# A decoder layer on one core: the x tile first in cross attention, the feed-forward's first norms made early, the smallest attention tile last

**Trace summary.** How to read it: one execution, slowest core, us unless ns; L and a number is a source line. 1 busy time by engine, 2 the same in 40 slices (tenths; PEclk the granted TensorE clock), 3 DMA queues, 4 the chain that set the end, 5 groups by cost and what they waited for, 6 DMA issues and landing times. The chain is left out here.

```text
span 1986.8 us, 26787 instructions
## 1 busy us (share of the span) xinstructions
PE 1798.6 (91%) x9824; PEld 1554.3 (78%) x9824; DVE 1026.7 (52%) x1898; ACT 843.7 (42%) x1708; POOL 200.3 (10%) x359
## 2 busy tenths in 40 slices
PE   5998878788899996899789978999999999999996
PEld 4897755577777876688478858999989899989996
DVE  3532538667778875464344325444445444464444
ACT  4320434356667765331255424433334433344443
POOL 0000522133333321100000000000000000000000
PEclk9999778968899997999789998999999999999998
DMA  5721433100000005130103102333334333344441
GB/s 171 236 97 39 140 100 120 57 1 1 1 1 1 1 1 209 56 144 1 64 14 135 43 32 96 127 127 127 127 127 159 127 127 127 127 159 142 154 136 60
DMA packets 110481, 184.55 MB, mean 93 GB/s; under 512 B 19125, under 2 KB 79493, under 8 KB 110304
## 3 DMA queue, kind: packets, MB, share of 16 engines
q1 hardware_dynamic: 99000, 158.22, 23.4%
q0 software_dynamic: 7536, 23.71, 3.5%
q10 hardware_dynamic: 3840, 1.23, 0.3%
HBM read 174.64 MB, written 12.73 MB: 94 GB/s over the span
## 5 line engine op out<-in xcount | busy, mean ns | idle before, releaser
L2770 DVE TENSOR_TENSOR mlp_dn_lo<-top_w_out_raw,mlp_dn_hi 128x1024 fp32r<-128x1024 f32 x96 | 117.6, 1225 | 299.3 <-ACT mlp_dn_hi L2693 299.3
L2610 PE MATMUL mlp_psU<-mlp_xT_hi,mlp_up_hi 128*128 128x384 f32 (+1 forms) x768 | 253.9, 331 | 5.3 <-DVE mlp_up_lo L2764 5.3
L2610 PE MATMUL mlp_psU<-mlp_xT_lo,mlp_up_hi 128*128 128x384 f32 (+1 forms) x768 | 252.1, 328 | 0.0
L2610 PE MATMUL mlp_psU<-mlp_xT_hi,mlp_up_lo 128*128 128x384 f32 (+1 forms) x768 | 252.0, 328 | 0.0
L2693 ACT CAST mlp_dn_hi<-top_w_out_raw 128x1024 fp32r<-128x1024 f32 x96 | 100.6, 1048 | 267.6 <-PE mlp_acc L2632 187.4
L2632 PE MATMUL mlp_acc<-mlp_dn_hi,mlp_h_hi 128*128 128x512 f32 x512 | 199.4, 389 | 0.0
L2632 PE MATMUL mlp_acc<-mlp_dn_hi,mlp_h_lo 128*128 128x512 f32 x512 | 199.2, 389 | 0.0
L2632 PE MATMUL mlp_acc<-mlp_dn_lo,mlp_h_hi 128*128 128x512 f32 x512 | 199.2, 389 | 0.0
L2610 PEld LDWEIGHTS mlp_psU<-mlp_xT_hi,mlp_up_hi 128*128 128x128 f32 x768 | 145.0, 189 | 9.4 <-issue 3.3
L2610 PEld LDWEIGHTS mlp_psU<-mlp_xT_lo,mlp_up_hi 128*128 128x128 f32 x768 | 145.1, 189 | 3.1
L2610 PEld LDWEIGHTS mlp_psU<-mlp_xT_hi,mlp_up_lo 128*128 128x128 f32 x768 | 145.0, 189 | 0.0
(11 more groups left out here) (415 smaller groups left out, 3982.2 us busy)
## 6 DMA issues: line engine op xcount, KB each, us to landing
top_w_out_raw<-in_w_up SPq DMA_DIRECT2D x48, 1024.0 KB
top_w_out_raw<-in_w_down SPq DMA_DIRECT2D x48, 1024.0 KB
cross_mem<-in_cache_mem_kv SPq DMA_DIRECT2D x8, 1024.0 KB, 5.0
qkv_w_raw<-in_w_in SPq DMA_DIRECT2D x8, 652.0 KB, 6.7
mem_w_raw<-in_w_mkv SPq DMA_DIRECT2D x8, 512.0 KB, 4.7
cmpin_raw<-in_cache_cmp_kv SPq DMA_DIRECT2D x32, 128.0 KB, 2.8
smp_sel<-in_cache_sel_kv SPq DMA_DIRECT2D x32, 128.0 KB
smp_sel<-in_cache_sel_kv POOLq DMA_DIRECT2D x32, 128.0 KB, 3.0
```

Source lines behind the costliest of these rows:

```text
L2610: m = nc.tensor.matmul(psU[n % 2][:, 0:w], a[:, u % 2, c, :], b[:, g % 2, c, 0:w], start=(c == 0 and n_pass == 0), stop=(c == KC - 1 and n ...
L2770: nc.vector.tensor_tensor(dn_lo[:, u % 2], dn_raw[:, k, a, :], dn_hi[:, u % 2].bitcast(F32), ALU.subtract).then_inc(s_dl, 1)
```

**Old kernel.**

| | us |
|---|---|
| time before, median of 3 runs (1976.99 to 1982.84) | 1977.76 |
| the profiled execution, its own time | 1988.42 |
| the profiled execution, its span | 1986.8 |
| TensorE busy (91% of the span) | 1798.6 |
| VectorE busy (52%) | 1026.7 |
| ScalarE busy (42%) | 843.7 |
| GpSimd busy (10%) | 200.3 |
| mean granted clock of TensorE | 0.934 of full |

**Reference program.**

```python
x = x + mix @ p['w_out']                      # mix: sparse attention and pooling
x = x + cross_attend(rms_norm(x, p['g_norm2']), mem_kv, p['w_mq'], p['w_mo'])
h = jax.nn.relu(rms_norm(x, p['g_norm3']) @ p['w_up'])
return x + (h * h) @ p['w_down']

def cross_attend(xn, mem_kv, w_mq, w_mo):     # 4 heads of 128, 256 memory tokens
    q = (xn @ w_mq).reshape(B, T, MEM_HEADS, MEM_HEAD_DIM)
    s = jnp.einsum('bthd,bmhd->bhtm', q, mem_kv[:, :, 0]) * (MEM_HEAD_DIM ** -0.5)
    pr = jax.nn.softmax(s, axis=-1)
    return jnp.einsum('bhtm,bmhd->bthd', pr, mem_kv[:, :, 1]).reshape(B, T, MEM_W) @ w_mo
```

**Change tried.** In prompt attention the tiles are taken in the order 1 to 7, then 0; tile 0's keys are still prepared first. In cross attention the x tile's transposes and query products come ahead of the transposes and the split of the prompt's memory, and the output weights are split between the first and second tile's work and not in iteration 0. Cross attention gets three squares, their roots and two scalings at its end, written to buffers that feed-forward then uses; the memory buffers of cross attention lie in the same space. The gain of the third norm is loaded there too.

```diff
@@ -1394,7 +1394,9 @@
 
     LAG = 2
     n_tiles = NT - 1
-    units = [(i, g) for i in range(n_tiles) for g in range(NG)]
+
+    order = list(range(1, n_tiles)) + [0]
+    units = [(i, g) for i in order for g in range(NG)]
 
     def key_blocks(u):
 
@@ -1410,14 +1412,16 @@
     def steps():
 
 
+        yield "prep", (0, 0)
         for s in range(3):
-            yield "prep", (0, s)
+            yield "prep", (order[0], s)
         for u in range(len(units) + 1):
             blocks = list(range(len(key_blocks(u - 1)))) if u else []
             prep = []
             if u < len(units):
                 i, g = units[u]
-                prep = [(i, 3), (i, 4)] if g == 0 else [(i + 1, s) for s in range(3) if i + 1 < n_tiles]
+                after = order[order.index(i) + 1:][:1]
+                prep = [(i, 3), (i, 4)] if g == 0 else [(k, s) for k in after for s in range(0 if k else 1, 3)]
 
             shares = [[], []] + [blocks[k * len(blocks) // 14:(k + 1) * len(blocks) // 14] for k in range(14)]
...
@@ -1510,8 +1514,13 @@
         s_od = ph.sem("output_drained")
         s_dve = ph.sem("vector_chain")
 
-        def prep_no(arg):
-            return 5 * arg[0] + arg[1]
+        preps = [arg for kind, arg in steps() if kind == "prep"]
+        prep_no = preps.index
+
+        def free_heads(room, k, n):
+
+            i_before = units[(n - 1) // HPG][0]
+            return n if 1 in (room, places(i_before, n - 1)[k]) else n - 1
 
...
@@ -1546,12 +1555,13 @@
                     nc.gpsimd.tensor_copy(q_dup[:, 1, :, :, 0:ROT], r).then_inc(s_qd, 1)
 
                 double_keys(0)
-                double_queries(0)
+                double_queries(order[0])
+                double_keys(order[0])
                 for kind, arg in steps():
-                    if kind == "prep" and arg[1] == 1 and arg[0] + 1 < n_tiles:
+                    if kind == "prep" and arg[1] == 1 and 0 < arg[0] < n_tiles - 1:
                         double_keys(arg[0] + 1)
-                    if kind == "prep" and arg[1] == 4 and arg[0] + 1 < n_tiles:
-                        double_queries(arg[0] + 1)
+                    if kind == "prep" and arg[1] == 4 and arg[0]:
+                        double_queries(order[order.index(arg[0]) + 1])
                     if kind == "scale":
...
-                        pe.wait_ge(s_ql, 5 * i + (3 if g == 0 else 5))
+                        pe.wait_ge(s_ql, prep_no((i, 2 if g == 0 else 4)) + 1)
                         a0, room, *_ = places(i, n)
                         if n >= room:
-                            pe.wait_ge(s_ea, n - room + 1)
+                            pe.wait_ge(s_ea, free_heads(room, 1, n))
...
-def cross_attention(nc, t, ident, o, x, raw, s_raw, mlp_loads):
+class MlpInputs:
+
+
+    FIRST = 3
+
+    def __init__(self, nc, shared, stat):
+        self.g_3 = shared[:, 0:DM]
+        self.junk = shared[:, DM:2 * DM]
+        self.xs = shared[:, 4 * DM:6 * DM].rearrange("p (k n) -> p k n", k=2)
+        self.stat = stat
+        self.s_g = nc.alloc_semaphore("mlp_gain_loaded")
+
+
+def cross_attention(nc, t, ident, o, x, raw, s_raw, mlp_loads, shared, mlp_in):
...
-        mem_p = ph.sb("mem_p", [P, n_kb, 2 * AW])
-        mem = ph.sb("mem", [P, MEM, n_kb, 2 * AW])
+        mem = shared[:, 0:4 * DM].rearrange("p (m k n) -> p m k n", m=MEM, k=n_kb)
+        mem_p = shared[:, 4 * DM:6 * DM].rearrange("p (k n) -> p k n", k=n_kb)
...
+                sp.wait_ge(s_so, DB - 1)
+                sp.dma_start(mlp_in.g_3, t["g_norm3"].broadcast_to([P, DM])).then_inc(mlp_in.s_g, 16)
...
@@ -2191,15 +2219,15 @@
                                                  pT_s[:, kb, h * DT:(h + 1) * DT], start=(kb == 0), stop=(kb == n_kb - 1))
                     m.then_inc(s_so, 1)
 
+                x_transposes(0)
+                q_products(0)
                 pe.wait_ge(s_pm, 16)
                 for kb in range(n_kb):
                     for h in range(MH):
                         m = nc.tensor.transpose(psT[kb][:, h, :], mem_p[:, kb, h * MD:(h + 1) * MD], ident[:, :])
                     m.then_inc(s_mt, 1)
+                q_transposes(0)
                 pe.wait_ge(s_mlo, 2)
-                x_transposes(0)
-                q_products(0)
-                q_transposes(0)
                 x_transposes(1)
                 q_products(1)
                 q_transposes(1)
...
@@ -2277,15 +2305,17 @@
                     nc.scalar.copy(oT_hi[:, :, 0:r], src).then_inc(s_oh, 1)
 
                 norm(0)
-                for kb in range(n_kb):
-                    act.wait_ge(s_mt, kb + 1)
-                    nc.scalar.copy(kT_hi[:, kb], psT[kb][:, :, :]).then_inc(s_mh, 1)
                 x_hi(0)
                 for c in range(KC):
                     weight_hi(c)
                 norm(1)
                 q_copy(0)
+                for kb in range(n_kb):
+                    act.wait_ge(s_mt, kb + 1)
+                    nc.scalar.copy(kT_hi[:, kb], psT[kb][:, :, :]).then_inc(s_mh, 1)
                 x_hi(1)
+                for c in range(KC, len(weights)):
+                    weight_hi(c)
                 q_copy(1)
                 norm(2)
                 q_hi(1)
...
-                    if j == 0:
-                        for c in range(KC, len(weights)):
-                            weight_hi(c)
...
@@ -2320,10 +2347,25 @@
                                          scale=scale, accum_out=sm_s[:, j % 2, 2:3]).then_inc(s_se, 1)
                     if j + 3 < NT:
                         x_hi(j + 3)
+
+                def first_squares(i):
+                    act.wait_ge(s_x, 2 * (i + 1))
+                    if i:
+                        act.wait_ge(s_fs, i)
+                    nc.scalar.activation(mlp_in.junk, x[:, i, :], ACT.Square,
+                                         accum_out=mlp_in.stat[:, 0, i, 0:1]).then_inc(s_fs, 1)
+
+                act.wait_ge(s_so, DB - 1)
+                first_squares(0)
                 act.wait_ge(s_spt, DB)
                 nc.scalar.copy(pT_s[:, :, :].rearrange("p k r -> p (k r)"), psH[:, 0:n_kb * R]).then_inc(s_spc, 1)
+                first_squares(1)
+                first_squares(2)
                 act.wait_ge(s_so, DB)
                 o_hi(i_s, r_s, out_s)
+                act.wait_ge(s_fm, 1)
+                nc.scalar.activation(mlp_in.stat[:, 0, 0:mlp_in.FIRST, 2], mlp_in.stat[:, 0, 0:mlp_in.FIRST, 1], ACT.Sqrt
+                                     ).then_inc(s_fr, 1)
 
             @block.vector
...
@@ -2382,16 +2424,16 @@
                     chain(nc.vector.reciprocal(st[:, 3:4], st[:, 2:3]))
                     nc.vector.tensor_scalar(prob_s[:, :], prob_s[:, :], st[:, 3:4], None, ALU.mult).then_inc(s_sp, 1)
 
+                norm(0)
+                x_lo(0)
                 dve.wait_ge(s_g, 16)
-                norm(0)
+                for c in range(KC):
+                    weight_lo(c)
+                norm(1)
                 for kb in range(n_kb):
                     dve.wait_ge(s_mh, kb + 1)
                     nc.vector.tensor_tensor(kT_lo[:, kb], psT[kb][:, :, :], kT_hi[:, kb].bitcast(F32),
                                             ALU.subtract).then_inc(s_mlo, 1)
-                x_lo(0)
-                for c in range(KC):
-                    weight_lo(c)
-                norm(1)
                 dve.wait_ge(s_z, 1)
                 dve.wait_ge(s_qt, 1)
...
@@ -2429,7 +2470,16 @@
                 sample_scale(DB - 1)
                 add_y(n_prompt - 1, 0)
                 add_y(n_prompt - 1, 1)
+                dve.wait_ge(s_fs, mlp_in.FIRST)
+                first = mlp_in.stat[:, 0, 0:mlp_in.FIRST]
+                nc.vector.tensor_scalar(first[:, :, 1], first[:, :, 0], 1.0 / DM, EPS, ALU.mult, ALU.add).then_inc(s_fm, 1)
                 o_lo(i_s, r_s, out_s)
+                dve.wait_ge(s_fr, 1)
+                chain(nc.vector.reciprocal(first[:, :, 3], first[:, :, 2]))
+                dve.wait_ge(mlp_in.s_g, 16)
+                dve.wait_ge(s_o, n_prompt)
+                for i in range(2):
+                    nc.vector.scalar_tensor_tensor(mlp_in.xs[:, i, :], x[:, i, :], first[:, i, 3:4], mlp_in.g_3, ALU.mult, ALU.mult)
                 add_y(i_s, 0)
                 add_y(i_s, 1)
...
                         g, i, h = arg
                         r = rows_of(i)
-                        pe.wait_ge(s_xn, i + 1)
+
+                        if i >= 2:
+                            pe.wait_ge(s_xn, i - 1)
                         for c in range(4):
...
                 for kind, arg, n in plan:
                     if kind == "norm":
-                        norm(0, arg)
-                        n_s += 1
+                        if arg >= mlp_in.FIRST:
+                            norm(0, arg)
+                            n_s += 1
...
-                dve.wait_ge(s_g, 16)
                 for kind, arg, n in plan:
                     if kind == "norm":
                         i = arg
+                        if i < 2:
```

(38 more changed lines are left out.)

**Outcome.** Faster: a run takes 1.0% less time than it did.

| | median us | runs | ratio to the kernel before | 95% interval |
|---|---|---|---|---|
| before | 1979.89 | 5 (1976.99 to 1982.90) | | |
| after | 1959.50 | 5 (1956.54 to 1967.44) | 0.9897 | 0.9882 to 0.9912 |

The change makes the kernel 20.4 us faster (17.4 to 23.4 us by the interval). 1961 us were forecast. The median before is here over five runs; the forecast started from 1977.76 us, the median of the first three.

A forecast was written before the change was run, and what follows sets the result against it. TensorE was taken to bound the kernel almost everywhere, with gains only at three stage boundaries where it idles or runs at a low clock: 4 + 8 + 5 = 17 us, from 1977.8 to 1961 us, range 1953 to 1970 us.

The forecast's parts named there:

- Cross attention, forecast 8 us: Start of cross attention: x tile first and output weights moved out of iteration 0, together 8 us less.
- the first query product would come 5.6 us earlier: Start of cross attention: with x first, the first query product near 971.4 instead of 977.0, 5.6 us earlier.
- hold back the second tile by 1.5 us: Cross attention: the memory's copy and subtraction, now between first and second tile, hold their banks for about 1.5 us.
- 4 us to the output weights: Cross attention, iteration 0: weight subtractions and ScalarE copies, ahead of probabilities and values, move where VectorE is idle: 4 us.
- Attention, forecast 4 us: Prompt attention: tile 0's heads filled with the last unit's blocks, 6 us less, minus about 2 us key preparation: 4 us.
- filling up the short heads of tile 0: Prompt attention: tile 0's short, latency-bound heads are filled with the last unit's 14 key blocks, 6 us less.
- one more key preparation before the first score: Start of prompt attention: one more key preparation before the first score costs about 2 us.
- the reading that TensorE, busy 15.67 of 17 us in the tail, had next to nothing to give there: End of prompt attention: TensorE is busy 15.67 of 17 us, so the tail's work only moves.
- Early norms, forecast 5 us: Start of feed-forward: two tiles scaled beforehand, earlier transposes and shorter run-up less the cost in cross attention, net 5 us.
- The idle time ahead of the first transposes: Start of feed-forward: after 7.46 us of TensorE idleness, the transposes can start about 5.5 us earlier.
- The run-up to the first up product: Start of feed-forward: the three-tile run-up shortens by about 1 us.
- The end of cross attention: End of cross attention: added squares, root and scalings partly delay the sample tile's last products, 1.5 us back.

**Why the prediction was right, and where its terms were off.**

The forecast was 1961 us, a gain of 17 us; measured were 1959.50 us and 20.4 us. The main cause of the gain is that TensorE waits less at three places, and each part timed alone carries its share: the start of cross attention 9.1 us, the order of the attention tiles 6.1 us, the early norms 3.2 us. The sum, 18.4 us, lies within the interval of the whole (17.4 to 23.4 us), so the runs show nothing beyond a sum of the parts.

- **Cross attention, forecast 8 us, measured 9.1 us.** The forecast said that the first query product would come 5.6 us earlier with the x tile first; it came 6.3 us earlier (12.1 to 5.8 us after the phase's beginning). It said that the split of the prompt's memory in high part and remainder, moved behind it, would hold back the second tile by 1.5 us; with only the start of cross attention changed, the stretch from the first query product to the first scores grew from 24.1 to 25.9 us. It gave 4 us to the output weights, whose split was moved out of the first prompt tile's pass (iteration 0); that term was undersized. There the wait for the transposed probabilities fell from 4.00 to 0.29 us, and the products behind it ran at full clock, 2.32 us and not 3.84 us for sixteen. Iteration 0 fell from 24.1 to 16.6 us; with the weights left there the kernel gained 3.0 us (0 to 6.1), with them moved 9.1 us (5.5 to 12.9). The Trainium skill's page "TensorE: Matmul & The Clock Gate", in its section on HAM oscillation, says that a long enough wait sends TensorE back to its slow clock so that the next work starts cold. The 4.00 us of wait with 3.84 us for sixteen products behind it, against 0.29 us with 2.32 us, agree.
- **Attention, forecast 4 us, measured 6.1 us (3.8 to 8.7), in the trace 7.9 us.** The forecast took 6 us for filling up the short heads of tile 0 with tile 7's last blocks, and counted 2 us for one more key preparation before the first score. The first score did come 1.8 us later (7.4 against 5.6 us after the masks were rounded). The term that was undersized is the filling: both ends of the phase together, this preparation included, became 7.4 us shorter (117.1 to 109.7 us) and not 4 us. With it goes the reading that TensorE, busy 15.67 of 17 us in the tail, had next to nothing to give there. Tile 7's last 14 blocks alone took 17.1 us; with four heads of tile 0 among them they took 19.4 us, while the other four heads of tile 0, with three blocks, took 12.5 us. In the tail alone TensorE's granted clock was 0.84, with the heads in it 1.00, so a part of its busy time was slow clock. A busy share is no measure of room: at half clock a product fills the record longer. The Trainium skill's page "Perfetto Trace Analysis" opens with a related warning: for judging how close a kernel is to its limit, the busy time of matmuls is a bad metric, because they are pipelined. These rows agree that the busy share misleads; what they show behind it is the clock.
- **Early norms, forecast 5 us, measured 3.2 us.** The norms of feed-forward's first three tiles and the scaling of two were made at the end of cross attention. The idle time ahead of the first transposes was forecast to fall by 5.5 us and fell by 5.7 us (7.46 to 1.75 us). Up to 2.4 us of that can come from the gain of the norm, which the change also loads earlier: in the kernel before, VectorE waited for this load when the sum of squares was ready. The run-up to the first up product shortened by 2.5 us (11.17 to 8.64 us), not 1 us. Part of this is that the transposes now begin at full clock (1.06 us for eight instead of 1.97 us), part that the third tile's root is already taken: its transposes follow the second's after 2.39 us instead of 3.72 us. The end of cross attention lost 0.7 us, not 1.5 us. By these terms it would be 7 to 8 us. What the forecast missed is 4 us given back where nothing was meant to change: the hidden blocks come every 8.31 us and not every 8.25 us. With only the buffers' places changed and the work as before, the kernel was 4.2 us slower (1.2 to 6.9); with the early norms and the 288 bytes per partition of the norms' statistics moved out of the way, it was 8.3 us faster and the blocks came every 8.25 us again. So the term was right in its mechanism and cut by a cost of placement.

That the forecast came within 1.5 us of the measured time is in part luck. Against the parts as timed alone, the norms' term was 1.8 us too large and the two others 2.1 and 1.1 us too small, so that the sum is off by 1.4 us only. The gain of the whole was 3.4 us larger than forecast, and 2.1 us of that are hidden in the time, because the median before rose from 1977.76 us in three runs to 1979.89 us in five.

The two traces alone would have misled. Their spans differ by 31.9 us, 11.5 us more than the timed runs do. Of it 4.6 us lie ahead of attention in unchanged code, 2.4 us are the slow end of the old order's attention phase (349.6 us against 347.2 us in the mean), and 3.9 us are the clock between the first query product and the first scores of cross attention (22.0 us in this one execution, 25.9 us for the same code with only that start changed). The timed medians and one profile for each part are what separated cause from chance, as far as they are separated: there is one profile of each kernel. The Trainium skill's page "TensorE: Matmul & The Clock Gate" says under "What's actually happening" that the chip judges TensorE's activity in windows that run on by themselves, so that the moment of a change of clock depends on where in one the first product falls; the clock that rose 2.6 us after the first query product in one execution and 5.2 us after it in another agrees with it.

What stays open: which access of the transposed x or the final gain suffers from the 288 bytes, and how much of the early norms' gain is the earlier load of the norm's gain. Neither was tried. The 1.5 us by which the stretch from the first to the last output product grew in both runs that changed only the cross start (159.5 to 161.0 and 161.1 us, but 160.1 us in the kernel after) are clock: in the last 17.6 us TensorE was busy 15.17 us at a granted clock of 0.90 (in the other run 15.07 us of 17.5, also at 0.90), where before it did the same products in 13.57 us at 1.00. What lowered the clock there in both, and not in the kernel after, is open.

**What to carry to other kernels.**

Look at the pauses between phases before the work within them: put the engine's first work behind the shortest chain of inputs, and make what the next phase needs first at the end of the one before. A long pause can cost twice, once as idle time and once as half clock after it (7.46 us idle, then eight transposes in 1.97 us; after 1.75 us idle they took 1.06 us). Work that is off the critical engine still costs when it stands ahead of a copy that this engine waits for; give it a place where its engine is idle. And when buffers are moved to make such a change possible, compare the period of the loops that were not touched: 0.06 us more for each of 64 blocks took half of the gain of the norms away.

**What the runs showed of the hardware that was not expected.**

The place of buffers alone changes TensorE's pace. With the same instructions in the same order, the 42 products of a hidden block took 8.31 us instead of 8.25 us, 0.7%, and the whole kernel 4.2 us (1.2 to 6.9) more. Shifting feed-forward's split operands by 8 KB did not do it; the 288 bytes (72 floats) per partition by which its transposed x and final gain lay further on did. The page's groups of the products with the down weights, in which it shows, of the run with only the places changed (count, then total us and mean ns):

```profile
L2631 PE MATMUL mlp_acc<-mlp_dn_lo,mlp_h_hi 128*128 128x512 f32 x512 | 200.7, 392 | 0.0
L2631 PE MATMUL mlp_acc<-mlp_dn_hi,mlp_h_lo 128*128 128x512 f32 x512 | 200.4, 392 | 0.0
L2631 PE MATMUL mlp_acc<-mlp_dn_hi,mlp_h_hi 128*128 128x512 f32 x512 | 199.4, 389 | 0.0
```

In the kernel before all three had 389 ns, and with the statistics moved all three had 390 ns. These products do not read the tiles that the 288 bytes shift, so by these rows it is not simply the read of a badly placed operand. But the ends of products are modelled in the profile, and how it divides a block's time among them is less sure than the distance of the blocks. The Trainium skill's page "SBUF — State Buffer", section "SBUF: two separate sides", says that on the engines' side only the port pair shared by VectorE and GpSimd makes anyone wait, and that TensorE never does. By that rule no access of another engine could be what slows TensorE here, so the place would have to act in another way, or the rule does not hold for this loop. The runs show that the place acts, by 0.06 us in each block; no run shows how.
